# Routing one-hots on GpSimd, gates worked out earlier, up splits directly behind the ranks

## What was changed

`onehot` is made on GpSimd, with sixteen instructions of 128 columns in the place of VectorE's two of 1024. It starts on a new semaphore, `ranks_set`, and `slot_pairs` waits for `oh_ready` on TensorE. `work_out_gates`, now with the four instructions on `token_gate`, stands between the two halves of `gathered` (the low parts of the first expert's token rows). VectorE's four splits of u0 follow `finish_ranks` without a break. GpSimd's waits for `h_out` and `out_set` stand behind the one-hots.

```diff
+                pool.wait_ge(ranks_set, p + 1)
+                for b in range(2):
+                    for e in range(NE):
+                        last = pool.tensor_scalar(onehot[b][:, e, :], const("iota"), per(rank)[:, b, e:e + 1], None,
+                                                  ALU.is_equal)
+                    last.then_inc(oh_ready, 1)
+                if p == 0:
+                    pool.wait_ge(h_out, 16)
+                    pool.wait_ge(out_set, 16)
                 pool.wait_ge(index_ready, p + 1)
...
-            pool.wait_ge(h_out, 16)
-            pool.wait_ge(out_set, 16)
             moe_pass(0)
...
                 def slot_pairs(e):
 
                     if e == 0:
+                        pe.wait_ge(oh_ready, 2 * p + 2)
                         pe.wait_ge(pairs_ready, p + 1)
...
-                TT(rank, rank, bank[6][:, 0:16], ALU.add)
+                TT(rank, rank, bank[6][:, 0:16], ALU.add).then_inc(ranks_set, 1)
                 then(dve.tensor_reduce(cmax, bank[6][:, 16:24], AX.X, ALU.max))
...
                 then(TT(gates, gates, cand, ALU.add))
+                for n in (0, 3):
+                    TS(token_gate[:, :, :, n], stretch(const("token"), NE), 1.0, None, ALU.mult)
+                then(TS(token_gate[:, :, :, 1], per(gates), 1.0, None, ALU.mult))
+                then(TT(token_gate[:, :, :, 2], per(gates), token_gate[:, :, :, 1].bitcast(F32), ALU.subtract))
 
             def moe_pass(p):
-                def place_tokens():
-                    for b in range(2):
-                        TT(onehot[b], spread(const("iota"), NE), stretch(per(rank)[:, b, :], P),
-                           ALU.is_equal).then_inc(oh_ready, 1)
-                    dve.wait_ge(oh_ready, 2 * p + 2)
-                    if p == 0:
-                        work_out_gates()
-                        ...
-                    dve.memset(gate_e, 0.0).then_inc(pairs_ready, 1)
...
                 if p:
-                    then(TS(rank, rank, -float(P), None, ALU.add))
-                    place_tokens()
+                    TS(rank, rank, -float(P), None, ALU.add).then_inc(ranks_set, 1)
                     gathered(first)
                     split("g", 0, first)
                 else:
-                    gathered(first)
+                    gathered(first, range(0, 1))
+                    work_out_gates()
+                    gathered(first, range(1, 2))
                     split("g", 0, 0, range(3, 4))
                     finish_ranks()
-                    split("u", 0, 0, range(0, 2))
-                    place_tokens()
-                split("u", 0, first, range(0 if p else 2, 4))
+                dve.memset(gate_e, 0.0).then_inc(pairs_ready, 1)
+                split("u", 0, first)
                 split("g", 1, first)
                 dve.wait_ge(pairs_done, p + 1)
```

More of the change, by code:

```diff
@@ L316, in half, with cols, per @@
             return ap[:, e * QUAD:(e + 1) * QUAD]
+        def cols(at, n=16):
+            return small[:, at:at + n]
+        def per(ap):
+            return ap.rearrange("p (b e) -> p b e", b=2)
+        rank = cols(144)
         ident = const("ident")
@@ L443, in decoder_trunk @@
         oh_ready = sem("oh_ready")
+        ranks_set = sem("ranks_set")
         rows_out = sem("rows_out")
@@ L2399, in _ @@
                     dve.wait_ge(x_ffn, 4)
[L2402 to L2406, removed]
             sel, logits, first, second, cand, gates = (cols(16 * n) for n in range(6))
             top1, top2, at_, g1, g2 = (cols(128 + 2 * n, 2) for n in range(5))
-            rank, cmax, rank_first = cols(144), cols(162, 1), cols(164, 2)
+            cmax, rank_first = cols(162, 1), cols(164, 2)
             e2 = top_gap
@@ L2471, in work_out_gates, with gathered @@
                 then(TT(gates, gates, cand, ALU.add))
+                for n in (0, 3):
+                    TS(token_gate[:, :, :, n], stretch(const("token"), NE), 1.0, None, ALU.mult)
+                then(TS(token_gate[:, :, :, 1], per(gates), 1.0, None, ALU.mult))
+                then(TT(token_gate[:, :, :, 2], per(gates), token_gate[:, :, :, 1].bitcast(F32), ALU.subtract))
             def moe_pass(p):
-                def place_tokens():
-                    for b in range(2):
-                        TT(onehot[b], spread(const("iota"), NE), stretch(per(rank)[:, b, :], P),
-                           ALU.is_equal).then_inc(oh_ready, 1)
-                    dve.wait_ge(oh_ready, 2 * p + 2)
-                    if p == 0:
-                        work_out_gates()
[L2481 to L2484, removed]
-                    dve.memset(gate_e, 0.0).then_inc(pairs_ready, 1)
-                def gathered(at1):
-                    for f in range(2):
+                def gathered(at1, fs_=range(2)):
+                    for f in fs_:
                         dve.wait_ge(ga_kept, at1 * 2 + (f + 1))
```

## The computation

```python
logits = (xt @ router)                         # 256 tokens x 8 experts
topv, topi = lax.top_k(logits, TOP_K)          # 2 experts a token
gates = jax.nn.softmax(topv, axis=-1)
...                                            # tokens sorted by expert, in blocks of 128
yb = lax.map(expert_block, (xb, block_expert)) # swiglu(xblk, wg[e], wu[e], wd[e])
y = yb.reshape(n_rows, d) * row_gate[:, None]
out = out.at[row_tok].add(y)
```

## The kernel as it stood

| what | value |
|---|---|
| median of 3 runs | 1580.93 us (1580.54 to 1581.57) |
| the profiled execution's own time | 1580.65 us |
| its span | 1578.8 us |
| busy TensorE / VectorE / ScalarE / GpSimd, share of the span | 98% / 80% / 68% / 5% |
| chain of waits, share of TensorE | 96% |
| granted clock of TensorE 615 to 623.5 us | 1.00 |
| granted clock 623.5 to 627 us, 627 to 630 us | 0.94, 0.50 |
| granted clock 630 to 640 us, 640 to 1570 us | 1.00, 1.00 |
| TensorE busy in 760 to 1570 us | 809.79 of 810 us |
| first matmul of g0, of u0, of the third piece of u0 on TensorE | 615.32, 620.91, 627.05 us |
| first pair product (`slot_pairs`), first matmul of g1 | 631.28, 632.98 us |
| start to start of two 512-column matmuls at granted clock 1.00 / 0.50 | about 0.23 / 0.43 us |

### Profiler output for the unedited kernel

How to read it: one execution, slowest core, us unless ns; L and a number is a source line. 1 busy time by engine, 2 the same in 40 slices (tenths; PEclk the granted TensorE clock), 3 DMA queues, 4 the chain that set the end, 5 groups by cost and what they waited for, 6 DMA issues and landing times.

```text
span 1578.8 us, 28727 instructions
## 1 busy us (share of the span) xinstructions
PE 1555.1 (98%) x10958; PEld 1359.9 (86%) x10958; DVE 1264.2 (80%) x1440; ACT 1073.8 (68%) x1323; POOL 80.2 (5%) x82
## 2 busy tenths in 40 slices
PE   8999999999999998999999999999999999999997
PEld 8988999999999887888888888888888888888886
DVE  5686754444567866999999999999999999999996
ACT  5545444444446455788888888888888888888885
POOL 0022000000000400000000000000000000000000
PEclk9999999999999999999999999999999999999999
DMA  8700655555344008999999999999999999999994
GB/s 313 234 2 3 220 186 184 186 187 187 122 163 152 3 17 307 359 377 361 391 393 361 389 393 362 394 390 358 393 389 359 393 390 359 392 391 358 390 379 158
DMA packets 189944, 447.76 MB, mean 284 GB/s; under 512 B 8208, under 2 KB 10784, under 8 KB 189728
## 3 DMA queue, kind: packets, MB, share of 16 engines
q1 hardware_dynamic: 186480, 434.46, 75.5%
q0 software_dynamic: 2688, 9.44, 2.7%
q10 hardware_dynamic: 688, 2.62, 0.5%
HBM read 438.63 MB, written 6.29 MB: 282 GB/s over the span
## 4 chain that ended last, share of the span: by engine, by line
PE 96%; DVE 2%; ACT 1%; issue 1%; DMA 0%; POOL 0%; SPq 0%; DVEq 0%; ACTq 0%; POOLq 0%
PE bank L789 28%; PE bank L791 27%; PE bank L790 27%; PE bank L770 9%; PE bank L1465 2%; ACT w_hi L1544 0%; DMA ring<-in_w_in 0%; PE bank L960 0%; PE bank L810 0%; DVE w_lo L2239 0%; PE bank L1428 0%; PE bank L1214 0%; DVE w_lo L1986 0%; PE bank L1105 0%; POOL out L740 0%
## 5 line engine op out<-in xcount | busy, mean ns | idle before, releaser
L1544 ACT ACTIVATE w_hi<-ring 128x1024 fp32r<-128x1024 f32 x812 | 858.6, 1061 | 334.5 <-PE bank L791 324.5
L2239 DVE TENSOR_TENSOR w_lo<-ring,w_hi 128x1024 fp32r<-128x1024 f32 x672 | 814.4, 1224 | 62.6 <-ACT w_hi L1544 12.9
L789 PE MATMUL bank<-w_hi,acts_hi 128*128 128x512 f32 (+1 forms) x1376 | 539.7, 392 | 3.5 <-DVE w_lo L2239 3.4
L791 PE MATMUL bank<-w_hi,acts_lo 128*128 128x512 f32 (+1 forms) x1376 | 533.6, 388 | 0.0
L790 PE MATMUL bank<-w_lo,acts_hi 128*128 128x512 f32 (+1 forms) x1376 | 532.8, 387 | 0.0
L789 PEld LDWEIGHTS bank<-w_hi,acts_hi 128*128 128x128 f32 x1376 | 258.9, 188 | 55.4 <-DVE w_lo L2239 4.5
L791 PEld LDWEIGHTS bank<-w_hi,acts_lo 128*128 128x128 f32 x1376 | 258.7, 188 | 53.8
L790 PEld LDWEIGHTS bank<-w_lo,acts_hi 128*128 128x128 f32 x1376 | 259.1, 188 | 50.8
L789 PE MATMUL bank<-acts_hi,w_hi 128*128 128x256 f32 x884 | 252.4, 286 | 2.7 <-DVE acts_lo L2146 1.7
L790 PE MATMUL bank<-acts_lo,w_hi 128*128 128x256 f32 x884 | 250.1, 283 | 0.0
L791 PE MATMUL bank<-acts_hi,w_lo 128*128 128x256 f32 x884 | 250.1, 283 | 0.0
(11 more groups left out here) (247 smaller groups left out, 1112.6 us busy)
## 6 DMA issues: line engine op xcount, KB each, us to landing
ring<-in_moe_wg SPq DMA_DIRECT2D x112, 1024.0 KB, 7.1
ring<-in_moe_wu SPq DMA_DIRECT2D x112, 1024.0 KB, 7.5
ring<-in_moe_wd SPq DMA_DIRECT2D x112, 1024.0 KB, 7.1
ring<-in_w_in SPq DMA_DIRECT2D x24, 1024.0 KB, 7.8
ring<-in_dense_wg SPq DMA_DIRECT2D x14, 1024.0 KB, 5.2
ring<-in_dense_wu SPq DMA_DIRECT2D x14, 1024.0 KB, 5.1
ring<-in_dense_wd SPq DMA_DIRECT2D x14, 1024.0 KB, 4.9
ring<-in_w_o SPq DMA_DIRECT2D x8, 1024.0 KB, 7.7
```

The lines of the kernel that those rows point to most:

```text
L789: pe.matmul(out_, a_hi, b_hi, start=first, stop=False, **kw)
L791: return pe.matmul(out_, a_lo, b_hi, start=False, stop=final, **kw)
L1544: return act.activation(o, i, ACT.Copy, **kw)
L2239: TT(w_lo[:, q, :], raw, w_hi[:, q, :].bitcast(F32), ALU.subtract).then_inc(lo_ready, 1)
```

## On the chip

The kernel now needs 0.59% more time.

The changed kernel takes 1590.43 us (median of 6 runs, 1589.84 to 1591.27) against 1580.99 us before (6 runs, 1580.54 to 1581.87). The ratio is 1.0059, with a 95% interval of 1.0049 to 1.0069: 9.4 us slower.

A forecast was written before the change was run, and what follows sets the result against it. The prediction took TensorE to bound this stretch. Pair products about 2.8 us earlier, reaching the end, with a 0.3 chance of a clock fall costing about 1.4 us, gave 1578.3 us, range 1576.4 to 1581.0.

The forecast's parts named there:

- sixteen of 128 columns I put at 0.53 us each, 8.5 us: GpSimd's one-hots after the ranks, ready near 619.8: priced at 8.5 us in all, ending near 628.4.
- the 1.6 us of waiting that was forecast: TensorE before the small pair products: ready near 626.8, it would wait 1.6 us for GpSimd's one-hots, ending near 628.4.
- The step on the stall: First up chunk on TensorE: 3.4 us of gap and 1.5 us of slow clock, 4.9 us in all, would go.
- 0.4 us of wait at its first split: First up chunk: VectorE's first split would end near 621.3, where TensorE wants it at 620.9, losing 0.4 us.
- The step on the clock: TensorE at the pair products: 1.6 us of waiting might drop the clock, costing about 1.4 us, chance 0.3.
- The prediction's strongest rival: GpSimd's one-hots, mostly fixed or slowed by VectorE, take 0.93 us each; clock falls; 1585.8 us; chance of slower 0.07.
- The forecast's own sum: Whole kernel: pair products about 2.8 us earlier, a 0.3 chance of losing 1.4 us to the clock; 1578.3 us stated.

## Review

### Why the prediction was wrong

**The main cause.** Sixteen one-hot instructions on GpSimd took 16.5 us, 621.12 to 637.63, and TensorE, done with its first up chunk at 628.2, stood 9.5 us for them and then worked at a granted clock of 0.50 for another 8.7 us (637.7 to 646.4). With the one-hots alone put back on VectorE, behind the up splits, and all the rest of the change kept, the kernel took 1576.47 us: 14.0 us less than the changed kernel, and 4.6 us less than the 1581.03 us of the kernel before beside it. The loss lies in that one part; the rest of the change, the earlier gates and the up splits directly behind the ranks, with the one-hots behind them, gains. How much of the gain each of these brings wasn't measured.

**Step that failed: "sixteen of 128 columns I put at 0.53 us each, 8.5 us".** It was scaled from instructions of 256 columns that took 0.93 us. With VectorE idle one takes 0.60 us, and the sixteen 9.3 us; that is the smaller error, 0.8 us. The larger one is that the price came from rows with next to no weight split beside them and was used where VectorE splits without a pause. While VectorE split weights (two inputs in SBUF, 128x1024, one each 1.15 us), a one-hot took up to 2.5 us. With VectorE held back until the one-hots were made they took 9.27 us, with four splits beside them 12.83 us, with eight 16.51 us: 0.9 us for each split, 7.2 us of the 16.5. The two errors make 8.0 us; with the 1.6 us of waiting that was forecast that is 9.6 us, and 9.5 us were measured. At 9.3 us the one-hots would have ended near 630.4, 2.2 us behind the first up chunk (an estimate from 621.12 + 9.27 and 628.2). The Trainium skill, page "SBUF — State Buffer", section "Who interferes with whom", says that a VectorE instruction with two SBUF inputs contends with a GpSimd instruction that reads SBUF, and so it was here. The same page's section "Summary: rules for kernel authors" says that the second one to issue is blocked fully until the first finishes. The trace differs in that: VectorE's splits beside GpSimd took 3.58 us for three and 4.72 us for four, against 3.49 and 4.62 us without it. VectorE hardly waited; GpSimd bore nearly all.

The trace of the kernel before already showed this price, once in each layer. In layer 1, VectorE's split and then GpSimd's tensor_scalar:

```profile
539.89 1.20 DVE L1994 TENSOR_TENSOR w_lo<-ring,w_hi 128x1024 fp32r<-128x1024 f32 x1
540.37 1.53 POOL L687 TENSOR_SCALAR ring<-arena 128x255 f32<-128x255 f32 x1
...
542.72 0.94 POOL L687 TENSOR_SCALAR ring<-arena 128x255 f32<-128x255 f32 x1
```

The one that runs beside the split takes 1.53 us, the same instruction without a split 0.94 us. VectorE wasn't idle beside the quick ones: its predicated copies out of PSUM (537.80 to 539.99) left the two tensor_scalars of 256 columns from 538.43 on at 0.93 us each (the second reached only some 0.4 us into the split). So what counts is which instruction VectorE runs, and the split is the one that costs.

**The step on the stall was right.** Freeing VectorE of the one-hots (2.3 us) and hiding the gates (1.8 us) was to take away 3.4 us of gap and 1.5 us of slow clock. The stretch of the first up chunk fell from 10.37 to 5.57 us, 4.8 us. I had put 0.4 us of wait at its first split; in this trace there is none to speak of, but the 32 matmuls that gather the first expert's token rows had come out 1.6 us longer and shifted both sides. In the run where only four splits stood beside the one-hots those matmuls were quick, and there the chunk began 0.3 us late.

**The step on the clock was mis-sized.** I gave a fall of TensorE's clock, worth 1.4 us, a chance of 0.3, for a wait of 1.6 us. The wait was 9.5 us, the clock fell in it, and the pair products and the next gate chunk took 3.43 and 8.05 us instead of 1.70 and 5.59: 4.2 us. Keeping TensorE at work for 8.4 us of the wait brought the time down by 2.4 us, to 1588.07. What the clock does behind a wait of 1.6 us stays open, as no run had one.

**The prediction's strongest rival is what came**: GpSimd mostly fixed in its time or slowed by VectorE's traffic, at 0.93 us for each one-hot and 1585.8 us. It was the traffic, at a mean of 1.03 us, with a longer time at half clock. The stated range ended at 1581.0 us and left this way out, though the 1.53 us row above spoke for it. The forecast's own sum is also loose by 0.2 us, which changes nothing: 2.8 us off 1580.93, and 0.3 of 1.4 us put back, make 1578.5 us, and 1578.3 was stated.

**Not the change's doing** is most likely 1.6 us of the 10.6 us between the two traces: the 32 gathering matmuls, ahead of the changed work on VectorE and TensorE, ran at a mean granted clock of 0.67 in the one profile and of 1.00 in the other. The slow form also came in two of the four experiments, the one with the one-hots on VectorE among them, and the quick form in the other two. In how many of the unprofiled runs it came isn't known.

### What to carry to other kernels

An engine that looks free (5% busy) isn't free at any moment you like: price work moved to GpSimd beside what VectorE does there, and count the VectorE instructions with two SBUF operands that will run in those microseconds. Here each of them, 128x1024 large, took 0.9 us out of GpSimd. Before work is moved to the slower engine, ask whether an order on the fast one does it: the same one-hots cost VectorE 2.3 us behind the last urgent split, where TensorE waited about 0.1 us for them. And a wait on TensorE can cost more than its length: behind the 9.5 us here, what followed took 4.2 us longer at the lower clock.

### What the runs showed of the hardware

- GpSimd's tensor_scalar with a per-partition scalar took 0.60 us at 128 columns with VectorE idle, and 0.93 us at 256 columns beside predicated copies of VectorE: by those two, about 0.27 us fixed and 2.6 ns a column (an estimate).
- The contention with these one-hots is one-sided. A split of VectorE is 0.03 us longer beside GpSimd (4.72 against 4.62 us for four), and GpSimd loses 0.9 us for it. Beside GpSimd's tensor_tensor of 768 columns it was less so: in the kernel before, the split at 534.29 took 1.40 us instead of about 1.22, and the tensor_tensor 2.53 us where the one ahead of it took 1.5.
- TensorE's clock fell to the lower level (1.2 GHz) in the same place in some runs and not in others. Ahead of the 32 gathering matmuls the engine is idle for 1.28 or 1.29 us in every profile; they took 5.46 or 5.47 us in three of the six profiled kernels, 3.84 us in the other three, and the upstream code is the same in all six.
- Tiny products didn't keep the clock up beside a short wait: after 1.10 us of idle time and 1.8 us of 4-column matmuls it stood at the lower level when the next chunk began, while 1.7 us of such matmuls without a wait left it up.
